# Modulation sums in 4 KB pieces in order of need, four vector blocks moved to VectorE, and the first query in another buffer

## The diff under test

Three things are changed. `AdaSum` works in pieces of 128 x 1024 (512 KB, 4 KB per partition), with an explicit list of slots: 80 pieces, of which the last 32 are the second part of `ada_w[1]`'s scale, its shift and the whole of `kv_ada_w`. Their sums land in `row_ffn`, `B` and `flat`, and the `add` calls on VectorE are placed anew. The vector blocks of TensorE fall from twelve to eight. The first query is copied to `F` and not to `Dw`, and stands ahead of the projection `o1` of the second group; `mlstm_y(1)` moves into the first `route`. The wait for the small bias vectors moves behind the first sixteen pieces.

```diff
-            eng.dma_start(self.slots[self.slot(n)], w.rearrange("(p k) n -> p k n", k=DC)[:, k, col:col + 2 * D]
-                          ).then_inc(self.loaded[self.slot(n)], 16)
+            if self.before[n] is not None:
+                eng.wait_ge(self.added, self.before[n] + 1)
+            eng.dma_start(self.slots[self.slot_of[n]], w.rearrange("(p k) n -> p k n", k=DC)[:, k, col:col + D]
+                          ).then_inc(self.loaded[self.slot_of[n]], 16)
...
-        for n in range(12):
-            src = (a["kv_ada_w"], n * WCOLS) if n < 4 else (a["ada_w"][1], G1 * D + (n - 4) * WCOLS)
-            blocks[f"vec{n}"] = (*src, VECTOR, 3 + n % 2)
+        for n in range(8):
+            blocks[f"vec{n}"] = (a["ada_w"][1], G1 * D + n * WCOLS, VECTOR, 3 + n % 2)
...
-        ada_slots = [src[:, n * 2 * D:(n + 1) * 2 * D] for src in (u_all, v_all) for n in range(4)]
+        ada_slots = [src[:, n * D:(n + 1) * D] for src in (u_all, v_all) for n in range(8)] + so
+                                (a["ada_w"][1], D, row_ffn[:, :]), (a["ada_w"][1], 0, B[:, :]),
+                                (a["kv_ada_w"], 0, flat[:, 0:D]), (a["kv_ada_w"], D, flat[:, D:2 * D])],
+                     ada_slots, [n if n < 16 else (4, 5, 6, 7, 16, 17)[(n - 16) % 6] if n < 48 else 4 + n % 4
+                                 for n in range(80)])
+        ADA = 80
-        ROW_AT, VEC_AT, VEC_EVERY = 34, 38, 7
+        ROW_AT, VEC_AT, VEC_EVERY = 34, 40, 9
...  GpSimd
-            ada.load(eng, DC, 2 * DC + 2)
+            ada.load(eng, 16, 38)
             mlstm_root(0)
-            ada.load(eng, 3 * DC + 2, DC - 2)
+            ada.load(eng, 54, 22)
             norm_root(2)
+            ada.load(eng, 76, 4)
...  TensorE
-                eng.wait_ge(mod_ready, 2 + g)
+                if g == 1:
+                    eng.wait_ge(mod_ready, 2)
+                    eng.wait_ge(ada.added, 8 * DC)
+                    column_sums(B, 0, DC, AUX[:, 4 * DC:5 * DC])
...
             query(0, "wq0", C, 0)
             query(0, "wq0", C, 1)
-            pj.whole(eng, "o1", 1, bank[3], Dw)
             turn_query(0)
             score_keys(0)
+            pj.whole(eng, "o1", 1, bank[3], Dw)
...  VectorE
-            eng.wait_ge(bias_in, 32)
-            eng.tensor_scalar(bi[:, :], bi[:, :], 1.0 / CAP, None, ALU.mult).then_inc(bias_ready, 1)
-            ada.add(eng, 0, 3)
+            ada.add(eng, 0, 5)
             mean(0)
             mean(1)
-            ada.add(eng, 3, 3)
+            ada.add(eng, 5, 5)
...
-            ada.add(eng, DC + 2, DC - 2)
-            ada.add(eng, 2 * DC, 4)
+            ada.add(eng, 22, 18)
             eng.wait_ge(cols_ps, 1)
...
-            ada.add(eng, 2 * DC + 4, 4)
+            ada.add(eng, 40, 12)
...
             weighed(1, 2, bank[1])
             weighed(2, 3, bank[2])
-            ada.add(eng, 3 * DC, DC)
+            ada.add(eng, 54, 2)
+            eng.wait_ge(row_ps, 1)
+            ada.add(eng, 56, 8)
+            eng.wait_ge(dve_step, add_mod(mod_col(0, SH2), AUX[:, 2 * DC:4 * DC], 2 * DC))
+            coefficients(coef_ffn[0], mod_col(0, SC2), FFN_NORM).then_inc(mod_ready, 1)
+            ada.add(eng, 64, 8)
             eng.wait_ge(pj.done, pj.through("out1", 0))
             add_mix(0, pair[1])
             mean(2)
+            ada.add(eng, 72, 4)
             evacuate(C, pair[2], coef_ffn[0], mod_col(0, SH2), 0, DC // 2).then_inc(xn_done, 1)
+            ada.add(eng, 76, 4)
             mlstm_scale(1)
-            for _ in route(0):
-                pass
-            mlstm_y(1, pair[0])
+            for n, _ in enumerate(route(0)):
+                if n == 9:
+                    mlstm_y(1, pair[0])
```

More of the change, by code:

```diff
@@ L205, with __init__ @@
 class AdaSum:
-    def __init__(self, ph, chip, mats, slots):
-        self.chip, self.mats, self.slots = chip, mats, slots
+    def __init__(self, ph, chip, mats, slots, slot_of):
+        self.chip, self.mats, self.slots, self.slot_of = chip, mats, slots, slot_of
         self.loaded = [ph.sem(f"ada_loaded{n}") for n in range(len(slots))]
         self.added = ph.sem("ada_added")
-    def slot(self, n):
-        return n if n < DC else 2 + n % 2
+        self.turn = [slot_of[:n].count(slot) for n, slot in enumerate(slot_of)]
+        self.before = [max([m for m in range(n) if slot_of[m] == slot], default=None) for n, slot in enumerate(slot_of)]
     def load(self, eng, first, count):
@@ L221, in load @@
             w, col, _ = self.mats[m]
-            if n >= DC:
-                eng.wait_ge(self.added, n - 1 if n >= DC + 2 else self.slot(n) + 1)
-            eng.dma_start(self.slots[self.slot(n)], w.rearrange("(p k) n -> p k n", k=DC)[:, k, col:col + 2 * D]
-                          ).then_inc(self.loaded[self.slot(n)], 16)
+            if self.before[n] is not None:
+                eng.wait_ge(self.added, self.before[n] + 1)
+            eng.dma_start(self.slots[self.slot_of[n]], w.rearrange("(p k) n -> p k n", k=DC)[:, k, col:col + D]
+                          ).then_inc(self.loaded[self.slot_of[n]], 16)
     def add(self, eng, first, count):
@@ L229, in add @@
             m, k = divmod(n, DC)
-            acc, factor = self.mats[m][2], self.chip.cs[:, k:k + 1]
-            eng.wait_ge(self.loaded[self.slot(n)], 16 * (1 if n < DC else (n - DC) // 2 + 2))
+            acc, factor, src = self.mats[m][2], self.chip.cs[:, k:k + 1], self.slots[self.slot_of[n]]
+            eng.wait_ge(self.loaded[self.slot_of[n]], 16 * (self.turn[n] + 1))
             if k == 0:
-                eng.tensor_scalar(acc, self.slots[self.slot(n)], factor, None, ALU.mult).then_inc(self.added, 1)
+                eng.tensor_scalar(acc, src, factor, None, ALU.mult).then_inc(self.added, 1)
             else:
                 eng.wait_ge(self.added, n)
-                eng.scalar_tensor_tensor(out=acc, in0=self.slots[self.slot(n)], scalar=factor, in1=acc,
-                                         op0=ALU.mult, op1=ALU.add).then_inc(self.added, 1)
+                eng.scalar_tensor_tensor(out=acc, in0=src, scalar=factor, in1=acc, op0=ALU.mult, op1=ALU.add
+                                         ).then_inc(self.added, 1)
 class Behind:
@@ L335, in network @@
                   "out0": (a["a_w_out"][0], 0, GROUP, 1), "out1": (a["a_w_out"][0], WCOLS, GROUP, 2)}
-        wide = [f"wq{n}" for n in range(4)] + [f"vec{n}" for n in range(12)]
+        wide = [f"wq{n}" for n in range(4)] + [f"vec{n}" for n in range(8)]
         for n in range(4):
             blocks[f"wq{n}"] = (a["peer_wq"][0], n * WCOLS, GROUP, 3 + n % 2)
-        for n in range(12):
-            src = (a["kv_ada_w"], n * WCOLS) if n < 4 else (a["ada_w"][1], G1 * D + (n - 4) * WCOLS)
-            blocks[f"vec{n}"] = (*src, VECTOR, 3 + n % 2)
+        for n in range(8):
+            blocks[f"vec{n}"] = (a["ada_w"][1], G1 * D + n * WCOLS, VECTOR, 3 + n % 2)
         CHAIN = ("K0", "K1", "Q0", "Q1", "V0", "V1", "O0", "O1", "OUT0", "OUT1", "WQ0", "WQ1", "WQ2", "WQ3")
@@ L351, in network @@
                  ("out0", 1), ("out1", 1)] + [(f"wq{j}", g) for g, j in FIRST[2:]]
-        order += [(f"vec{n}", 0) for n in range(12)] + [(f"{name}/{g}", 0) for g in range(G) for name in CHAIN]
+        order += [(f"vec{n}", 0) for n in range(8)] + [(f"{name}/{g}", 0) for g in range(G) for name in CHAIN]
         pj = Project(ph, weight_slots, blocks, order)
-        VECTORS = 12
+        VECTORS = 8
         so = [v_all[:, (8 + g) * D:(9 + g) * D] for g in range(G)]
-        ada_slots = [src[:, n * 2 * D:(n + 1) * 2 * D] for src in (u_all, v_all) for n in range(4)]
-        ada = AdaSum(ph, chip, [(a["ada_w"][0], 0, sc0[:, :]), (a["ada_w"][0], 2 * D, cols[:, :]),
-                                (a["ada_w"][0], 4 * D, sc0[:, :]), (a["ada_w"][1], 0, flat[:, :])], ada_slots)
+        ada_slots = [src[:, n * D:(n + 1) * D] for src in (u_all, v_all) for n in range(8)] + so
+        ada = AdaSum(ph, chip, [(a["ada_w"][0], 0, sc0[:, 0:D]), (a["ada_w"][0], D, sc0[:, D:2 * D]),
+                                (a["ada_w"][0], 2 * D, cols[:, 0:D]), (a["ada_w"][0], 3 * D, cols[:, D:2 * D]),
+                                (a["ada_w"][0], 4 * D, sc0[:, 0:D]), (a["ada_w"][0], 5 * D, sc0[:, D:2 * D]),
+                                (a["ada_w"][1], D, row_ffn[:, :]), (a["ada_w"][1], 0, B[:, :]),
[3 more added lines that the diff above has]
+        ADA = 80
         mq = flat[:, 0:D].rearrange("p (h t) -> p h t", h=ML_H)
@@ L486, in _ @@
             eng.dma_start(bf[:, :], a["kv_b_f"].rearrange("(h o) -> h o", o=1)).then_inc(f_in, 16)
-            eng.wait_ge(ada.added, 5)
+            eng.wait_ge(ada.added, 10)
             pj.load(eng, "k")
-            eng.wait_ge(ada.added, 6)
+            eng.wait_ge(ada.added, 12)
             pj.load(eng, "q")
-            eng.wait_ge(ada.added, 8)
+            eng.wait_ge(ada.added, 16)
             for name in ("v0", "v1", "o0", "o1", "out0", "out1"):
@@ L516, in _ @@
```

(85 more changed lines are left out.)

## The computation

```python
cs = silu(c)
for l in range(2):
    mod = cs @ ada_w[l] + ada_b[l]                 # (1024) @ (1024, 6144)
    sh1, sc1, g1, sh2, sc2, g2 = split(mod, 6)
    xn = rmsnorm(x, mix_norm[l]) * (1 + sc1) + sh1
    y = mlstm(xn, ...) if l == 0 else fox(xn, ..., k_sh, v_sh, f_cum)
    x = x + g1 * y
    xn = rmsnorm(x, ffn_norm[l]) * (1 + sc2) + sh2
    x = x + g2 * peer(xn, ...)                     # 8 heads x top 16 of 16384 experts
    if l == 0:
        mod = cs @ kv_ada_w + kv_ada_b             # (1024) @ (1024, 2048)
        k_sh, v_sh, f_cum = shared_kv(x, mod, kv_w, ...)
```

## Baseline

| what | value |
|---|---|
| median of 3 runs | 1916.64 us (1910.59 to 1917.10) |
| the profiled execution's own time, its span | 1922.47 us, 1920.7 us |
| PE, DVE, ACT, POOL busy | 1583.0, 998.8, 386.8, 1055.8 us |
| read from HBM | 680.94 MB, 355 GB/s over the span |
| share of the chain that ended last | PE 39%, DMA 24%, POOL 13%, issue 10%, DVE 9% |

### Profiler output for the unedited kernel

How to read it: one execution, slowest core, us unless ns; L and a number is a source line. 1 busy time by engine, 2 the same in 40 slices (tenths; PEclk the granted TensorE clock), 3 DMA queues, 4 the chain that set the end, 5 groups by cost and what they waited for, 6 DMA issues and landing times.

```text
span 1920.7 us, 13337 instructions
## 1 busy us (share of the span) xinstructions
PE 1583.0 (82%) x4016; PEld 688.8 (36%) x4016; DVE 998.8 (52%) x2372; ACT 386.8 (20%) x906; POOL 1055.8 (55%) x1083
## 2 busy tenths in 40 slices
PE   2997768999899978998997767998998677777777
PEld 2644434433333333443442223444443222222222
DVE  4445471676665553354457763344467765444442
ACT  1111311221111213232121213232221212111111
POOL 2000165666555575455466775545547677666663
PEclk9988879999999999999998998999999999999999
DMA  9973279899999999999999999999989999999996
GB/s 349 380 264 131 94 264 397 308 404 403 404 404 404 404 407 389 387 386 370 402 406 359 365 358 370 363 403 327 403 312 377 358 375 375 370 367 366 368 376 269
DMA packets 209819, 682.90 MB, mean 356 GB/s; under 512 B 20147, under 2 KB 20821, under 8 KB 205654
## 3 DMA queue, kind: packets, MB, share of 16 engines
q0 software_dynamic: 152064, 570.49, 77.4%
q1 hardware_dynamic: 56624, 110.17, 15.5%
q10 hardware_dynamic: 1062, 1.40, 0.2%
HBM read 680.94 MB, written 1.05 MB: 355 GB/s over the span
## 4 chain that ended last, share of the span: by engine, by line
PE 39%; DMA 24%; POOL 13%; issue 10%; DVE 9%; another core or an unknown queue 3%; ACT 2%; SPq 0%; DVEq 0%; POOLq 0%; ACTq 0%
PE pair L966 21%; PE pair L181 12%; DMA net_u<-in_peer_u,net_cols 8%; DMA net_v<-in_peer_v,net_cols 7%; POOL net_v L560 6%; POOL net_u L560 6%; DVE net_u L1708 3%; DMA net_u<-in_ada_w 3%; DMA net_w<-in_b_w_qo 3%; DMA net_w<-in_peer_wq 2%; PE pair L201 1%; DVE net_sc L236 1%; DMA net_bfg<-in_a_b_f 1%; PE pair L588 1%
## 5 line engine op out<-in xcount | busy, mean ns | idle before, releaser
L966 PE MATMUL pair<-net_v,net_diag 128*128 128x512 f32 x2048 | 992.2, 623 | 193.5 <-DMA net_v<-in_peer_v,net_cols 97.4
L560 POOL DMA_INDIRECT net_v<-in_peer_v,net_cols x512 | 510.3, 997 | 413.2 <-PE pair L966 213.3
L966 PEld LDWEIGHTS pair<-net_v,net_diag 128*128 128x128 f32 x2048 | 379.8, 196 | 752.5 <-issue 536.6
L560 POOL DMA_INDIRECT net_u<-in_peer_u,net_cols x512 | 507.7, 992 | 250.9 <-issue 139.1
L1708 DVE SCALAR_TENSOR_TENSOR net_u<-net_u,pair 128x1024 f32<-128x1024 f32 x384 | 463.4, 1216 | 278.3 <-DMA net_u<-in_peer_u,net_cols 199.3
L181 PE MATMUL pair<-net_w,net_work 128*128 128x512 f32 x640 | 303.1, 620 | 29.0 <-issue 11.8
L1296 ACT ACTIVATE net_diag<-ident,net_cols 128x128 f32<-128x128 f32 x512 | 179.9, 393 | 681.0 <-issue 237.7
L1708 DVE SCALAR_TENSOR_TENSOR net_u<-net_u,net_x_tok 128x1024 f32<-128x1024 f32 x128 | 155.5, 1220 | 102.7 <-DMA net_u<-in_peer_u,net_cols 88.1
L181 PEld LDWEIGHTS pair<-net_w,net_work 128*128 128x128 f32 x640 | 125.6, 200 | 181.6 <-issue 180.1
L201 PE MATMUL pair<-net_w,silu_c 128*1 128x512 f32 x192 | 85.4, 598 | 0.0
L224 POOL DMA_DIRECT2D net_u<-in_ada_w x28 | 15.2, 543 | 122.1 <-DVE net_cols L236 38.5
(11 more groups left out here) (231 smaller groups left out, 953.4 us busy)
## 6 DMA issues: line engine op xcount, KB each, us to landing
net_u<-in_ada_w POOLq DMA_DIRECT2D x28, 1024.0 KB, 7.4
net_w<-in_peer_wq SPq DMA_DIRECT2D x12, 2048.0 KB
net_w<-in_ada_w SPq DMA_DIRECT2D x8, 2048.0 KB
net_w<-in_kv_w SPq DMA_DIRECT2D x8, 2048.0 KB
net_w<-in_b_w_qo SPq DMA_DIRECT2D x8, 2048.0 KB
net_u<-in_peer_u,net_cols POOLq DMA_INDIRECT x512
net_v<-in_peer_v,net_cols POOLq DMA_INDIRECT x512
net_w<-in_kv_ada_w SPq DMA_DIRECT2D x4, 2048.0 KB
```

What stands on the lines that cost most here:

```text
L560: eng.indirect_dma_start(slot, None, rows, bass.IndirectOffsetOnAxis(ap=idx[:, i, k:k + 1], axis=0)).then_inc(landed, 16)
L966: mm = eng.matmul(acc[q % 2][:, at], diag[n % DIAGS][:, :], vb[n % V_SLOTS][:, at], start=(k == 0), stop=(k == SEL - 1))
```

## A guess before measuring

The prediction took full DMA engines to bound the stage beside the first gathers and VectorE's modulation sums the opening. 1916.6 - 20 (vector blocks) - 12 (earlier first gather) = about 1885 us, between 1870 and 1902.

## Timing with the edit

The edit saved 1.9% of the run time.

| what | before | after |
|---|---|---|
| median (lowest to highest), 10 runs each | 1913.22 us (1906.95 to 1925.98) | 1877.78 us (1872.27 to 1886.09) |
| ratio, with its 95% interval | | 0.9811 (0.9785 to 0.9837) |
| the same two kernels again, 7 and 4 runs | 1912.40 us | 1869.84 us, ratio 0.9791 (0.9761 to 0.9821) |
| the profiled execution's own time, its span | 1922.47 us, 1920.7 us | 1885.47 us, 1883.7 us |
| PE, DVE, POOL busy | 1583.0, 998.8, 1055.8 us | 1546.6, 1023.6, 1087.2 us |

The kernel became faster by 35 us in the first set of runs and by 43 us in the second; 32 us had been forecast. The u gathers are counted from 0 in all that follows, so number 256 is the first one behind 256 steps.

The account below looks back on a forecast made before the run.

Parts of the forecast that it names:

- The vector blocks, forecast 20 us: Stage beside the first gathers: taking out four blocks, 8 MB at 404 GB/s, should give back 20 us whole.
- that rate for the whole stage: Beside the first gathers: DMA engines move 404 GB/s in every window, so each megabyte costs 2.5 us.
- The opening, forecast 12 us: Before the first gather: takes 8 MB more, yet the first gather starts at about 218 us, not 230.5.
- no longer waiting for the small bias vectors: First sum of the opening: it waited until 17.6 us; held by its 8 MB of data alone, gains about 6 us.
- The projection ahead of the first query: Opening, before the first gather: the first query passes ahead of a projection of about 3.4 us.
- The 1 us that the forecast gave back: First route: mlstm_y, moved inside it, gives back perhaps 1 us of the opening's gain.
- The 3.6 us of matmuls: End of the opening's sums: TensorE no longer holds line 662's 3.6 us of matmuls until after them.
- Eighteen half pieces: VectorE, 153.5 to about 180.5 us: eighteen half-size sums at some 1.2 us, 22 us plus waiting, about equal to eight wide.

## Looking back

### Why the prediction was right, and which of its terms were mis-sized

The prediction said: four vector blocks (8 MB) leave a stage that the DMA engines fill, worth 20 us; the opening takes their sums and still ends 12 us earlier; both are carried to the end; about 1885 us, 1870 to 1902, with the first gather at about 218 us. Measured were 1877.78 us and, in a second set, 1869.84 us, against 1913.22 and 1912.40 us before. The direction and the two causes were right; the sizes of both terms were too small. That the total came as near as it did is in part luck: the opening's 12 us held 6 us that a second trace of the kernel before does not show, and left out 7.6 us that were there.

The main cause of the outcome is twofold, by two traces of each kernel. The first expert gather starts at 205.8 and 207.5 us in place of 230.5 and 222.0 us, a mean of 19.6 us earlier, and the first 256 steps of gathers take 826.0 and 822.8 us in place of 852.3 and 856.1 us, a mean of 29.8 us less. The other 255 take 802.7 us on average, 798.9 us before, a difference smaller than the spread between executions of one program (793.9 to 811.5 us over eight traces). The two gains together are 49 us, the timed runs show 35 and 43 us, and in the four profiled executions the mean span fell by 44.5 us; how much of this is spread is open.

Point by point:

- **The vector blocks, forecast 20 us: right in kind, too small.** With the four blocks alone put back (and their sums taken out of the opening), the first 256 gathers took 850.7 us, as before the change; the mean of three traces with twelve blocks is 853.0 us and of five with eight 825.9 us, so the blocks cost 27 us. The bytes alone are 8.4 MB / 404 GB/s = 21 us; the other 6 us were not isolated. Between gathers 64 and 128 both versions ran at 404 to 405 GB/s, and 16.6 of the 27 us lie there. The prediction took that rate for the whole stage, but before the change the first 64 gathers ran at 337 and 344 GB/s in two traces and numbers 128 to 256 at 389 and 382. That the bytes are the cost is argued, not isolated: the blocks also took TensorE time where it is over 90% busy even with eight of them (176.0 us of 191.6), and by the two profile pages that work fell from 85.4 to 59.1 us. For the bytes speaks the chain of waits from gather 64 to 128 in the first trace of the kernel before: the landing of u gathers has a share of 59% in it, that of v gathers 13%, the blocks' matmuls 10%. The run that put the blocks back also moved their spacing from nine steps to seven, which was not tried alone.
- **The opening, forecast 12 us: too small, and one of its terms stood on one execution.** The forecast expected about 6 us from no longer waiting for the small bias vectors ahead of the first sum. Against the trace it was read from, TensorE's first column sums did begin 5.6 us earlier (36.41 and 30.77 us), but in a second trace of the kernel before, with the wait in place, they began at 30.90 us, so the term was that execution's. The bias vectors landed at 17.6 us in the trace that the forecast was read from, but at 12.0 us in the second trace of the same kernel and at 9.7 us in the changed kernel with the wait put back, whose first gather came only 0.4 to 2.1 us later and whose time, 1878.97 us (ratio 0.9789), shows no loss. What the wait costs where they land late, and how often they do, is open.
- **The projection ahead of the first query, forecast 3.4 us: mis-sized, 6.9 us.** One `pj.whole` is sixteen matmul records in the profile, not eight. With the old order put back the chain shows 17.18 us of matmuls in place of 10.32, and the first gather starts at 213.7 us, 6.2 to 7.9 us later. From the first residual to the first gather the old order took 5.1 to 5.5 us more. The 1 us that the forecast gave back for the part of the mLSTM that now stands inside the first `route` was 1.66 us.
- **The 3.6 us of matmuls that TensorE no longer holds back until the sums are done: right, and 1.7 us more.** These matmuls left the chain, and so did the 1.7 us between the residual and their start, in which they waited for the coefficients of the next norm. By the second trace of before, the projection behind the first residual began at 179.4 us and now at 168.6 us, 10.8 us earlier; 5.5 us of it is the residual itself, done at 168.6 us in place of 174.1.
- **Eighteen half pieces in about the time of eight wide ones ahead of the first residual: right.** In the second trace of before they took 26.8 us (144.8 to 171.6), now 28.9 us (137.15 to 166.08). The sums that came in from the vector blocks cost more than nothing all the same: with the four blocks given back to TensorE the first gather starts at 196.5 us, 9 to 11 us earlier.
- **Not in the forecast at all: 7.6 us ahead of that stretch.** Sixteen of the 32 column sums now run while the last half of the first modulation is still being added, so only 3.59 us of them stand behind it, not 7.00; the projections behind them start 4.0 us earlier. And the sums in pieces of 512 KB keep the DMA engines full, so what the mLSTM's first mask waits for is ready at 115.5 us in place of 124.1 us, 8.6 us earlier. TensorE had waited 3.3 us for that mask; now it doesn't wait.

The last point is read from the bytes that the DMA engines moved between 80 and 120 us, one number for each microsecond, in the first and in the second trace of before, then in the first of after:

```profile
GB/s 414 344 348 162 57 102 367 395 401 444 430 397 393 432 418 397 96 215 377 387 350 395 410 406 434 426 397 428 387 425 173 18 8 221 332 442 373 418 432 459
```

```profile
GB/s 127 403 408 401 389 457 389 438 397 424 385 66 172 426 362 367 403 410 434 412 422 383 416 420 418 168 96 172 410 389 285 373 352 408 440 434 393 449 391 440
```

```profile
GB/s 401 408 397 410 408 391 403 395 401 408 399 395 412 389 406 395 406 401 399 389 391 391 387 391 381 393 412 397 401 395 414 399 401 397 410 397 401 381 393 296
```

Before, the two pieces of 1 MB land nearly together, and until the first is added and its successor under way there are holes, down to 8 GB/s in the first trace and to 66 in the second. After there are none. The two buffers more are not the reason: with four buffers in place of six, 2 MB in flight as before, the mask was ready at 116.7 us and the time was 1869.13 us, against 1869.84 us with six on the same chip. That leaves the size of the pieces and their new order and placing, which were not tried apart; the one-by-one landing speaks for the size. The Trainium skill, page "Perfetto Trace Analysis", section "DMA Optimizations", gives two rules that pull apart here: larger DMAs saturate the memory's bandwidth better, and splitting them may let some start sooner, which may help where the DMA engines are generally idle. The traces agree with the second, though the engines were far from idle before (a share of 0.89 and 0.96 in these 40 us): 338 and 363 GB/s in pieces of 1 MB, 396 GB/s in pieces of 512 KB. Of the first there is no sign at this size.

Taken term by term against the second trace of before, the opening's 16.2 us are: 4.0 from the column sums in two halves, 3.6 from the mask that no longer holds TensorE (together 7.6 us earlier when the first masked product of the mLSTM is done), less 2.1 for the longer run of sums behind it, 5.3 from the matmuls no longer held back and their wait, 6.9 from the projection, less 1.7 for the mLSTM part in the route; sum 16.0. Against the first trace 5.5 us come on top for the bias vectors, and part of the rest lies in TensorE's granted clock, whose levels are 1.2 and 2.4 GHz: the sixteen records of the projection behind the first masked product took 8.83 us in that first trace, with a mean of 0.76 of 2.4 GHz in the window from 120 to 140 us, and 6.97 us after, with 0.95. TensorE had waited 3.64 us for the mask just before; but so it had, 3.33 us, in the second trace, where the clock was full in that window (1.00) and the projection took 6.97 us, so the wait alone doesn't explain it.

### What to carry to other kernels

Where a stage runs at the DMA engines' full rate, price what leaves it by its bytes first, and look in another stage for both idle DMA time and idle time of the engine that is to do the work; here 21 us of bytes (27 us measured) were bought for 9 to 11 us of the opening. A stream that is consumed as it lands wants pieces small enough that the wait for one is not the wait for all: here halved pieces filled the stream with the same 2 MB in flight, and two more buffers added nothing. More buffers without halving the pieces were not tried. A term read off a single wait in a single trace, of a small transfer above all, may be that execution's and not the kernel's; the second trace of the kernel before showed it.

### What the runs showed of the hardware that was not expected

- The landing of the same two small bias transfers moved between 9.7, 12.0 and 17.6 us in three executions, the first of the changed kernel with the wait put back and the others of the kernel before; in the last of them VectorE had waited 9.7 us for it.
- A multiply-add on VectorE over 128 x 1024 took 1.28 us and over 128 x 2048 2.35 us, so the halved pieces cost 9% more of VectorE's time (2.57 us against 2.35 us for the pair), while VectorE still waited for pieces between most of its sums from 60 to 115 us.
- An identical program of 255 steps took between 793.9 and 811.5 us over eight traces, a spread of 17.6 us. What the blocks or the order around the first query cost when put back was 3 to 8 us in the times, inside the intervals of four runs; parts of that size could be told apart only by where their lead stood in the trace.
